# A gated output bias added to x on GpSimd instead of by one-row matmuls, and a LayerNorm weight multiplied on VectorE

**Profiler page.** How to read it: one execution, slowest core, us unless ns; L and a number is a source line. 1 busy time by engine, 2 the same in 40 slices (tenths; PEclk the granted TensorE clock), 3 DMA queues, 4 the chain that set the end, 5 groups by cost and what they waited for, 6 DMA issues and landing times.

```text
span 642.4 us, 12763 instructions; the slowest of 8 cores (630.3 to 642.4 us)
## 1 busy us (share of the span) xinstructions
PE 537.5 (84%) x4258; PEld 273.7 (43%) x4313; DVE 407.4 (63%) x609; ACT 294.3 (46%) x386; POOL 314.0 (49%) x311
## 2 busy tenths in 40 slices
PE   0044885889999999999999899999999999898930
PEld 0031435435544554455444543464346534553310
DVE  4538804877568766775677468846884677247454
ACT  2341352653746364736483557355734662353021
POOL 8002013511728471857186606752675467513676
PEclk9999997989999999999999899999999999899975
DMA  8999999514421462147213920293027201602342
GB/s 154 198 210 170 154 194 204 107 65 139 162 34 66 152 214 33 66 138 227 34 66 95 269 35 34 71 287 73 33 69 231 34 34 63 203 11 57 102 161 98
DMA packets 42546, 76.22 MB, mean 119 GB/s; under 512 B 4561, under 2 KB 26705, under 8 KB 42354
## 3 DMA queue, kind: packets, MB, share of 16 engines
q1 hardware_dynamic: 32594, 59.74, 31.9%
q0 software_dynamic: 9888, 15.66, 15.9%
HBM read 64.57 MB, written 16.78 MB: 127 GB/s over the span
## 4 chain that ended last, share of the span: by engine, by line
PE 65%; DMA 13%; issue 6%; DVE 6%; POOL 4%; SPq 2%; ACT 2%; DVEq 0%; ACTq 0%; POOLq 0%
PE pF L369 39%; PE pF L437 13%; DMA win<-w_in 8%; PE pF L391 5%; DMA xin<-x 3%; PE pF L438 2%; PE pT L356 2%; SPq L283 2%; DMA fball<-x 1%; PE pF L414 1%; PE pF L400 1%; DVE arena L745 1%; PE pF L403 1%; POOL fball L1060 1%; POOL fball L1058 1%
## 5 line engine op out<-in xcount | busy, mean ns | idle before, releaser
L369 PE MATMUL pF<-hT,win 128*128 128x512 bf16 x1246 | 284.5, 386 | 14.6 <-DMA win<-w_in 8.2
L369 PEld LDWEIGHTS pF<-hT,win 128*128 128x128 bf16 x1280 | 125.2, 99 | 165.2 <-issue 26.4
L437 PE MATMUL pF<-wout,arena 128*128 128x512 bf16 x434 | 104.3, 380 | 1.5 <-issue 1.1
L596 ACT ACTIVATE fball<-fball,fstat 128x1024 f32<-128x1024 f32 x32 | 39.7, 1239 | 96.5 <-DVE fstat L833 96.3
L1058 POOL TENSOR_TENSOR fball<-fball,gpbt 128x1024 f32<-128x1024 f32 x31 | 72.9, 2353 | 12.5 <-ACT fball L596 12.5
L1060 POOL TENSOR_TENSOR fball<-fball,gpbt 128x1024 f32<-128x1024 f32 x31 | 72.9, 2352 | 4.4
L532 ACT ACTIVATE xn<-xin,lstat 128x1024 bf16<-128x1024 f32 x32 | 39.6, 1241 | 71.4 <-DVE lstat L727 71.3
L816 DVE SCALAR_TENSOR_TENSOR fball<-fball,pF 128x512 f32<-128x512 f32 x64 | 43.7, 683 | 44.1 <-PE pF L438 33.1
L1030 POOL TENSOR_TENSOR scr<-ubuf 128x527 f32<-128x527 f32 x32 | 34.1, 1065 | 63.2 <-ACT ubuf L561 40.3
L437 PEld LDWEIGHTS pF<-wout,arena 128*128 128x128 bf16 x448 | 39.9, 98 | 49.6 <-issue 9.5
L391 PE MATMUL pF<-v,wconv 128*128 128x64 bf16 x1280 | 41.7, 195 | 12.5 <-issue 6.7
(11 more groups left out here) (110 smaller groups left out, 685.1 us busy)
## 6 DMA issues: line engine op xcount, KB each, us to landing
xin<-x SPq DMA_DIRECT2D x32, 512.0 KB, 8.8
fball<-x SPq DMA_DIRECT2D x32, 512.0 KB, 8.0
y<-fball SPq DMA_DIRECT2D x32, 512.0 KB, 2.8
win<-w_in POOLq DMA_DIRECT2D x5, 1024.0 KB, 60.7
v<-vsrc SPq DMA_DIRECT2D x64, 68.0 KB, 2.6
arena<-arena SPq DMA_DIRECT2D x64, 64.0 KB, 2.4
wout<-w_ada POOLq DMA_DIRECT2D x4, 512.0 KB, 16.0
arena<-w_ada POOLq DMA_DIRECT2D x4, 512.0 KB, 34.8
```

The source lines that it names most:

```text
L369: ins = e.matmul(bk[:], lhsT=win[:, kc, m * 128:(m + 1) * 128], rhs=hT[:, kc, :], start=(kc == 0), stop=(kc == 7))
L437: e.matmul(bk[:], lhsT=lhs, rhs=wout[:, kc, h * 512:(h + 1) * 512], start=(kc == 0), stop=False)
L596: e.activation(out=fbuf[r], in_=fbuf[r], func=AF.Identity, bias=fnm[r][:], scale=frs[r][:]).then_inc(S["fin"], 1)
```

**Timings so far.**

| what | value |
|---|---|
| median of 3 runs | 640.3 us (640.18 to 641.76) |
| profiled execution, its own time | 643.9 us |
| its span (slowest core) | 642.4 us |
| busy: TensorE / VectorE / ScalarE / GpSimd | 537.5 / 407.4 / 294.3 / 314.0 us |
| the chain that ended last | TensorE 65%, DMA 13%, issue 6%, VectorE 6%, GpSimd 4% |
| HBM traffic | 64.57 MB read, 16.78 MB written |

**Task.**

```python
shift, scale, gate = split(SiLU(c) W_ada + b_ada)
h   = LN(x) * (1 + scale) + shift
[u_a | z_a | glu_b | z_b] = h W_in + b_in
y_a = SiLU(z_a) * ls * GroupLinear(CausalMultiPool(u_a) - u_a)      (4 groups)
y_b = SiLU(z_b) * PW(SiLU(LN(DWConv31(GLU(glu_b)))))
y   = concat(y_a, y_b) W_out + b_out
x'  = LN_post(alpha * x + gate * y),  alpha = 2^(1/4)

y = jnp.concatenate([y_a, y_b], axis=-1) @ w_out + b_out
x = layer_norm(DEEPNORM_ALPHA * x + gate[:, None, :] * y) * ln_post_g + ln_post_b
```

**Patch.** The one-row matmul of each output projection group is dropped. The gated bias, divided by alpha, is computed once as a full tile of 128 equal rows (`brep`), for which b_out is loaded broadcast to 128 partitions. GpSimd adds it to the loaded x, one pass of 128x1024 per tile (`with_bias`), and VectorE's residual waits for that pass instead of the load. Of the affine pass, the multiplication by the LayerNorm's weight moves from GpSimd to VectorE (`affine_mul`, 32 passes of 128x1024, put at several places of its list); GpSimd keeps the addition. The four passes `with_bias` of a block stand in GpSimd's list behind the copies of the halos and ahead of the first `rs_f`.

```diff
@@ -52,10 +52,10 @@
     "csq", "std", "lnv", "fin",
 
     "init", "repi", "wconv", "bmask", "modcol", "rep", "gate", "bprow", "fold", "htm", "l_mv", "l_nm",
-    "pooled", "cvo", "var", "rstd", "cnorm", "vh", "v", "yb", "ya", "opev", "f_mv", "f_nm", "affd",
+    "pooled", "cvo", "var", "rstd", "cnorm", "vh", "v", "yb", "ya", "opev", "f_mv", "f_nm", "affm", "affd",
     "dchain",
 
-    "identf", "l_rs", "halou", "halov", "wsum", "f_rs", "aff", "pchain",
+    "identf", "l_rs", "halou", "halov", "wsum", "withb", "f_rs", "aff", "pchain",
 )
 
 
@@ -144,7 +144,7 @@
         S = {n: es.enter_context(nc.semaphore(n)) for n in SEMS}
 
         colt = sb("colt", [128, NCOL], F32)
-        bprow = sb("bprow", [1, D], BF16)
+        brep = sb("brep", [128, D], BF16)
         gpbt = sb("gpbt", [128, 2 * D], F32)
         ident = sb("ident", [128, 128], BF16)
         onesbf = sb("onesbf", [128, 128], BF16)
@@ -236,7 +236,7 @@
         wa = [wof[:, i * 2048:(i + 1) * 2048] for i in range(4)] + [arena[:, i, :] for i in range(4)]
         wg = fball[:].rearrange("p a b -> p (a b)").bitcast(BF16).rearrange("p (c n) -> p c n", n=D)
         gate = gpbt[:, 0:D]
-        boutst = gpbt[0:1, D:2 * D]
+        boutst = gpbt[:, D:2 * D]
 
         def xcount(n):
             return 16 * (n // 3 + 1)
@@ -296,7 +296,7 @@
             for n in range(3, 5):
                 load_x(n)
             e.dma_start(out=gate, in_=rows[0:1, :].broadcast_to([128, D])).then_inc(S["d_brow"], 16)
-            e.dma_start(out=boutst, in_=rows[1:2, :]).then_inc(S["d_bout"], 16)
+            e.dma_start(out=boutst, in_=rows[1:2, :].broadcast_to([128, D])).then_inc(S["d_bout"], 16)
             for n in range(5, 8):
                 load_x(n)
             for k in range(NT):
@@ -429,14 +429,13 @@
                     e.wait_ge(S["ya"], 4 * b + 4)
                     if b == 0:
                         e.wait_ge(S["fold"], 8)
-                        e.wait_ge(S["bprow"], 2)
                 bk = take("op", b, i)
                 for kc in range(8):
                     lhs = (yak(b)[:, kc, s * 128:(s + 1) * 128] if kc < 4
                            else ybk(b)[:, kc - 4, s * 128:(s + 1) * 128])
-                    e.matmul(bk[:], lhsT=lhs, rhs=wout[:, kc, h * 512:(h + 1) * 512], start=(kc == 0), stop=False)
-                e.matmul(bk[:], lhsT=onesbf[0:1, :], rhs=bprow[0:1, h * 512:(h + 1) * 512],
-                         start=False, stop=True).then_inc(S["op"], 1)
+                    ins = e.matmul(bk[:], lhsT=lhs, rhs=wout[:, kc, h * 512:(h + 1) * 512],
+                                   start=(kc == 0), stop=(kc == 7))
+                ins.then_inc(S["op"], 1)
 
             e.wait_ge(S["init"], 1)
             e.wait_ge(S["xn"], 1)
@@ -812,7 +811,7 @@
                 n, h = 4 * b + i // 2, i % 2
                 r = n % NF
                 e.wait_ge(S["op"], 8 * b + i + 1)
-                e.wait_ge(S["d_f%d" % r], 16 * (n // NF + 1))
+                e.wait_ge(S["withb"], n + 1)
                 ins = e.scalar_tensor_tensor(
                     out=fbuf[r][:, h * 512:(h + 1) * 512], in0=fbuf[r][:, h * 512:(h + 1) * 512], scalar=ALPHA,
                     in1=bank("op", b, i)[:], op0=ALU.mult, op1=ALU.add)
@@ -832,6 +831,14 @@
                 e.wait_ge(S["f_mv"], n + 1)
                 e.scalar_tensor_tensor(out=fnm[r][:], in0=fmv[r][:, 0:1], scalar=-1.0, in1=frs[r][:],
                                        op0=ALU.mult, op1=ALU.mult).then_inc(S["f_nm"], 1)
+
+            def affine_mul(n):
+                r = n % NF
+                if n == 0:
+                    e.wait_ge(S["d_gpb"], 16)
+                e.wait_ge(S["fin"], n + 1)
+                e.tensor_tensor(out=fbuf[r], in0=fbuf[r], in1=gpbt[:, 0:D],
+                                op=ALU.mult).then_inc(S["affm"], 1)
 
             e.wait_ge(S["identf"], 4)
             e.tensor_copy(out=ident[:], in_=identf).then_inc(S["init"], 1)
@@ -898,13 +905,19 @@
                 more = k + 1 < NT
                 if more:
                     stats_x(nx)
+                if b >= 1:
+                    affine_mul(4 * (b - 1) + 1)
+                if more:
                     stats_x(nx + 1)
                 if b >= 1:
                     nm_f(4 * (b - 1) + 3)
+                    affine_mul(4 * (b - 1) + 2)
                 glu(k, 0)
                 glu(k, 1)
                 if more:
                     nm_x(nx)
+                if b >= 1:
+                    affine_mul(4 * (b - 1) + 3)
                 glu(k, 2)
                 glu(k, 3)
                 if k == 0:
@@ -949,10 +962,8 @@
                                         in1=gate[:, h * 512:(h + 1) * 512], op=ALU.add).then_inc(S["gate"], 1)
                     e.wait_ge(S["gate"], 2)
                     e.wait_ge(S["d_bout"], 16)
-                    for h in range(2):
-                        e.tensor_tensor(out=bprow[0:1, h * 512:(h + 1) * 512], in0=gate[0:1, h * 512:(h + 1) * 512],
-                                        in1=boutst[0:1, h * 512:(h + 1) * 512],
-                                        op=ALU.mult).then_inc(S["bprow"], 1)
+                    e.scalar_tensor_tensor(out=brep[:], in0=gate, scalar=1.0 / ALPHA, in1=boutst,
+                                           op0=ALU.mult, op1=ALU.mult).then_inc(S["bprow"], 1)
                     e.wait_ge(S["d_wout"], 16 * 8)
                     for kc in range(8):
                         if kc < 4:
@@ -966,6 +977,8 @@
                         residual(b, i)
                         if i in (3, 5):
                             nm_f(4 * b + (i - 3) // 2)
+                        if i == 5:
+                            affine_mul(4 * b)
                     nm_f(4 * b + 2)
                 else:
                     for i in range(4):
@@ -974,23 +987,29 @@
                     for mo in range(4):
                         yb_out(k, mo)
                     nm_f(4 * b + 1)
+                    affine_mul(4 * b)
                     for g in range(4):
                         ya_out(k, g)
+                    affine_mul(4 * b + 1)
                     for i in range(4, 8):
                         residual(b, i)
                     nm_f(4 * b + 2)
+                    affine_mul(4 * b + 2)
                     residual(k, 0)
                     nm_f(4 * b + 3)
+                    affine_mul(4 * b + 3)
                     for i in range(1, 8):
                         residual(k, i)
                         if i in (3, 5, 7):
                             nm_f(4 * k + (i - 3) // 2)
+                        if i in (5, 7):
+                            affine_mul(4 * k + (i - 5) // 2)
                     nm_f(4 * k + 3)
-
+                    affine_mul(4 * k + 2)
+
+                    affine_mul(4 * k + 3)
                     r = 3
-                    e.wait_ge(S["fin"], 4 * NT)
-                    chain(e.tensor_tensor(out=fbuf[r], in0=fbuf[r], in1=gpbt[:, 0:D], op=ALU.mult))
-                    chained()
+                    e.wait_ge(S["affm"], 4 * NT)
                     e.tensor_tensor(out=fbuf[r], in0=fbuf[r], in1=gpbt[:, D:2 * D],
                                     op=ALU.add).then_inc(S["affd"], 1)
 
@@ -1050,13 +1069,17 @@
                 e.wait_ge(S["d_v8"], 128 * k)
                 e.tensor_copy(out=vsrc[:, :, :, 0:NH], in_=vsrc[:, :, :, NV:NV + NH]).then_inc(S["halov"], 1)
 
+            def with_bias(n):
+
+                r = n % NF
+                e.wait_ge(S["d_f%d" % r], 16 * (n // NF + 1))
+                if n == 0:
+                    e.wait_ge(S["bprow"], 1)
+                e.tensor_tensor(out=fbuf[r], in0=fbuf[r], in1=brep[:], op=ALU.add).then_inc(S["withb"], 1)
+
             def affine(n):
                 r = n % NF
-                if n == 0:
-                    e.wait_ge(S["d_gpb"], 16)
-                e.wait_ge(S["fin"], n + 1)
-                chain(e.tensor_tensor(out=fbuf[r], in0=fbuf[r], in1=gpbt[:, 0:D], op=ALU.mult))
-                chained()
+                e.wait_ge(S["affm"], n + 1)
                 e.tensor_tensor(out=fbuf[r], in0=fbuf[r], in1=gpbt[:, D:2 * D],
                                 op=ALU.add).then_inc(S["aff"], 1)
 
@@ -1120,9 +1143,11 @@
                 if k == 0:
 
                     e.wait_ge(S["fold"], 8)
-                    e.wait_ge(S["bprow"], 2)
+                    e.wait_ge(S["bprow"], 1)
                     e.dma_start(out=gpbt[:], in_=gpb[:, :]).then_inc(S["d_gpb"], 16)
                 if b >= 0:
+                    for s in range(4):
+                        with_bias(4 * b + s)
                     rs_f(4 * b)
                     rs_f(4 * b + 1)
                     affine(4 * b)
@@ -1131,7 +1156,11 @@
             b = NT - 1
             rs_f(4 * (b - 1) + 3)
             affine(4 * (b - 1) + 2)
+            with_bias(4 * b)
+            with_bias(4 * b + 1)
             affine(4 * (b - 1) + 3)
+            with_bias(4 * b + 2)
+            with_bias(4 * b + 3)
             rs_f(4 * b)
```

**Predicted.** TensorE was taken to set the pace at each block's end (84% of the span), row loads, GpSimd and final stores the last 25 us. Terms: -21 + 5 + 5 - 5 - 2 + 2 = -16, so 624 us, 8 times in 10 between 614 and 634.

**Effect.** Slower: a run takes 1.5% more time than it did.

The changed kernel takes 652.2 us (median of 4 executions, the fastest 649.1), where the kernel before takes 640.6: a ratio of 1.0154, 95% interval 1.0118 to 1.0191. It is slower; the forecast was 624 us. (One of the four executions was disturbed, at 716.2 us: the median counts it and the ratio does not, so 652.2 divided by 640.6 is not quite the ratio.) The profiled execution took 649.05 us, its slowest core spans 647.4 us.

What follows compares the result with a forecast made beforehand.

Steps and rivals of the forecast that it cites:

- terms for the last block and the end: Last block and end: net 5 us back from the last tiles' chain, 2 us more from the last block's groups.
- those for the body: Blocks 1 to 6: 21 us back from TensorE, less 5 us for hT and 5 us for held-up bank releases.
- The value of the one-row matmuls: TensorE's output projection: each group gives back about 0.43 us, 3.4 us in each of blocks 1 to 6, 21 us in all.
- multiplications that hold up the release of PSUM banks: VectorE, amid the gating passes and residuals: bank releases held up about 0.8 us per block, 5 us in all.
- 5 us more for hT: Next block's start: hT's second half ready near 392.5 us where TensorE could start at 391.7; 0.8 us lost per block.
- The rival with waits behind GpSimd: Six blocks: VectorE waits 2 us behind GpSimd at four multiplications each, up to 48 us, TensorE seeing half; 648 us; slower 0.05.
- the last tiles' chain: End: GpSimd's chain per tile shrinks from 4.7 to 2.35 us, an addition precedes the residual; net 5 us back.
- the last block's groups: Last block: its output projection groups, without one-row matmuls, give 2 us more back.
- The broadcast of b_out: Start: the bias's 512 KB broadcast load costs some 2 us, where transfers at 154 to 210 GB/s set the pace.

**Why the prediction was wrong.**

**The main cause.** The bias addition on GpSimd costs 12.6 us in the last block and the end (2.9 and 9.7 us), and the body, six blocks of 512 tokens, returns only 5.7 us against it. With the change undone for the last eight tiles alone the kernel took 0.9945 of the kernel before; with the bias part alone (multiplication left on GpSimd) it took 1.0152 of it, as much as the whole change (1.0154); with the multiplication part alone, 1.0054. The prediction forecast 16 us less. Its terms for the last block and the end were wrong by 19.6 us (-7 forecast, +12.6 measured) and those for the body by 5.3 us (-11 forecast, -5.7 measured).

**The value of the one-row matmuls was right.** The prediction took 0.43 us per group, about 21 us in blocks 1 to 6, from groups that start 2.15 us apart where eight ordinary matmuls take 1.72. Once VectorE's three multiplications at the start of each block were cut to one column, the six blocks took 22.5 us less than in the kernel before. Without the third, whose time varies most from core to core, that is 3.4 us a block.

**What VectorE's list would take from it was sized wrongly.** The prediction allowed 0.8 us a block, 5 us in all, for multiplications that hold up the release of PSUM banks, and 5 us more for hT, the next block's transposed input. The wait for hT did not come: ahead of a block's first input matmuls TensorE waited 0.0 us in the median of 48 cases and 1.5 us at most. With the multiplications in it, VectorE's list cost 16.8 of the 22.5 us. Two things were missed in the sum. First, TensorE's 3 us come just where the next block begins, so every pass of VectorE's list behind the residuals is 3 us later in terms of that block, before any is added. In block 5 on core 0 its first gating pass started 2.5 us later into the block than before, behind a root that GpSimd delivered late (2.07 us of idle time) and a multiplication of 1.2 us, and with one more such multiplication between them the passes that free the pointwise stage's banks started 2.2 us later. TensorE waited 1.8 to 2.3 us for them in every block from 2 to 6, on every core, some 10 us in all. Second, a pause of TensorE can cost more than its length: behind 16 of these 40 pauses the next stage ran at a granted clock of 0.80 to 0.85 and took up to 8.75 us, where the kernel before needs 7.07 at 1.00; that is about 3 us per core. Behind the other 24 pauses, of the same length, the clock stayed at 1.00, and what decides between the two is not shown. The remaining 3 us or so are not assigned.

The rival with waits behind GpSimd, which the prediction priced at 648 us, had the sign right and the place only in part: without any multiplication on VectorE, with the bias part alone, the passes that free the banks were just as late (18.5 us into the block), through GpSimd's own list.

The Trainium skill, "TensorE: Matmul & The Clock Gate", section "HAM oscillation — how this bites in real kernels", describes how a matmul stream with waits in it is put back to the lower clock, there behind every wait. The traces agree in part: the clock was 0.80 to 0.85 behind 16 of the 40 pauses and 1.00 behind the other 24. With the pauses gone (multiplications of one column) it was 1.00 in all 40 cases, and a block took 61.5 us in the median.

**The end had the wrong sign.** The prediction set -5 us for the last tiles' chain and -2 us for the last block's groups. The end, from block 7's own pointwise matmuls on, measured +9.7 us, and the stretch ahead of it, from block 6's pointwise matmuls to block 7's, +2.9 us.
- It counted GpSimd's pass per tile as halved, from 4.7 to 2.35 us, as if that shortened the end. From the end of the last residual to the end of the kernel it took 15.7 us, where the kernel before takes 15.3; with the multiplication part alone, which has the same halved pass, it took 15.7 as well. The roots and the negated means kept the last additions of GpSimd 4.9 us apart on core 0 (they start at 629.68, 634.58 and 639.47 us). GpSimd waited 1.65 us before each of the last two for VectorE's multiplication. The last one listed here is tile 30's:

```profile
633.36 1.24 ACT L595 ACTIVATE fball<-fball,fstat 128x1024 f32<-128x1024 f32 x1 [3.65 <-DVE fstat L832]
634.58 2.34 POOL L1083 TENSOR_TENSOR fball<-fball,gpbt 128x1024 f32<-128x1024 f32 x1 [1.65 <-DVE fball L840]
...
637.25 0.57 POOL L1039 TENSOR_TENSOR fstat<-fstat,nhalf 128x1 f32<-128x1 f32 x1
637.99 0.16 DVE L832 SCALAR_TENSOR_TENSOR fstat<-fstat 128x1 f32<-128x1 f32 x1 [3.56 <-POOL fstat L1039]
638.10 1.23 DVE L840 TENSOR_TENSOR fball<-fball,gpbt 128x1024 f32<-128x1024 f32 x1
638.25 1.24 ACT L595 ACTIVATE fball<-fball,fstat 128x1024 f32<-128x1024 f32 x1 [3.65 <-DVE fstat L832]
639.47 2.34 POOL L1083 TENSOR_TENSOR fball<-fball,gpbt 128x1024 f32<-128x1024 f32 x1 [1.65 <-DVE fball L840]
```

  ScalarE had normalized tile 30 by 634.60 (the first line), but VectorE multiplied it only at 638.10. In VectorE's list the negated mean of tile 31 stands ahead of that multiplication, and the root of tile 31 that it waits for stands behind GpSimd's addition of tile 29. So the interval is a loop through GpSimd and VectorE: addition 2.3, root 0.9, negated mean 0.3, multiplication 1.2 and 0.1 us to the next addition. ScalarE is not on it; its pass at 638.25 is tile 31's. The loop follows from where the multiplications were put in VectorE's list; no run puts them ahead of the negated means.
- It named the addition between load and residual, but not what stands behind it in GpSimd's list: the roots of tiles 28 and 29 waited for the additions of tiles 30 and 31, whose loads had not landed. Moving the two roots ahead shortened the end from 66.5 to 62.6 us.
- It didn't see that the last block has no halo copies, which in the other blocks keep GpSimd waiting until the convolution's normalization is over. Without them the additions ran beside it from 558.98 us on, and VectorE's pass took 3.91 instead of 2.28 us, on the path to the last pointwise matmuls. Holding the additions back gave the 2.9 us back (45.7 to 42.7 us).

The remaining 5.8 us of the end are read, not isolated. With the two roots ahead, counted from the start of block 7's pointwise matmuls (medians of the eight cores), the load of tile 30 landed 2.5 us later than before (38.0 instead of 35.5), its residual started 4.7 us later (40.4 instead of 35.6), the difference being mostly the bias addition of 2.1 us between the two, and the last residual ended 5.5 us later (46.9 instead of 41.4). The 0.4 us behind it make up the rest. The later load leads back to the bias addition too, as the lists read: it is issued behind the store of tile 27, whose last pass waits, through the negated mean of tile 27 in VectorE's list, for the first residual of tile 28, and that residual started 3.3 us later (26.1 instead of 22.8), behind its own bias addition.

The Trainium skill, "SBUF — State Buffer", section "Who interferes with whom", states that a VectorE instruction with two SBUF inputs contends with a GpSimd instruction that reads SBUF, and that the ports they share are locked exclusively. The traces agree: the pass with two SBUF inputs took 3.91 us beside the additions and 2.28 us without them.

**The start.** The broadcast of b_out was set at 2 us. In the changed kernel the first pointwise matmuls came 0.5 us later than before; in the five other runs that keep the broadcast they came 1.2 to 3.1 us later, and 0.7 us later in the one without it (one execution each, on two other chips). That fits 2 us or less, and this term did not decide the outcome.

**What to carry to other kernels.**

A stage that gets shorter on the bounding engine moves the next stage toward everything that the other engines still have in their lists, so measure how late those lists already are in that stage's own time (here the gating passes), not their idle time per block. An operation that waits for a transfer must not stand ahead of small operations on whose result other engines wait: look in the list for what is behind it, above all in the last block, where the waits that keep order elsewhere are missing. In a pipeline's end, take the interval of two tiles from the whole loop through the engines and their lists; halving one engine's pass left the stretch behind the last residual at 15.7 us, where it had been 15.3.

**What the hardware showed that was not expected.**

A matmul with a contraction of one row cost its group 0.43 us, twice the 0.21 us of an ordinary matmul of the same width: the weight loads stood idle for 0.42 us ahead of its own and for 0.23 us ahead of the one behind it. And short waits of TensorE, 1.9 us in all, were followed by a stage 1.5 us longer at a granted clock of 0.82, though TensorE had been busy for 13.97 + 3.62 us right before them; waits of 1.8 to 2.3 us had this sequel in 16 of 40 cases and none in the other 24.
